# The shift as a 129th column of the samples' products in the first mixer, its sums of squares in two steps, and four of its squares on VectorE

**Profiler page.** The page is one execution under the profiler, slowest core; times in us unless marked ns, Lnnn a source line. Parts: engine busy times, 40 slices in busy tenths (PEclk is TensorE's granted clock), DMA queues, the critical chain, the costliest instruction groups (busy, mean ns, idle before and its releaser), DMA issues.

```text
span 1465.3 us, 27106 instructions; the slowest of 8 cores (1461.3 to 1465.3 us)
## 1 busy us (share of the span) xinstructions
PE 1403.6 (96%) x9219; PEld 738.2 (50%) x9374; DVE 1050.5 (72%) x1114; ACT 788.1 (54%) x966; POOL 331.0 (23%) x780
## 2 busy tenths in 40 slices
PE   3989999999999999999999999999999999999996
PEld 2544544455555444444566655445555544444444
DVE  4757677586797877689746456667769876777996
ACT  2365355484565638466626515546647564655553
POOL 3312211132222213222113002112212221222220
PEclk9999999999999999999999999999999999999998
DMA  9986894579575545565546535355444445445723
GB/s 213 226 164 92 122 155 73 91 127 176 99 123 94 91 72 100 90 110 98 95 85 104 89 59 87 64 92 90 77 81 83 75 80 85 73 72 99 165 55 116
DMA packets 62252, 151.72 MB, mean 104 GB/s; under 512 B 12962, under 2 KB 27938, under 8 KB 61604
## 3 DMA queue, kind: packets, MB, share of 16 engines
q0 software_dynamic: 34272, 124.53, 51.6%
q1 hardware_dynamic: 27844, 25.44, 5.8%
HBM read 252.42 MB, written 17.85 MB: 184 GB/s over the span
## 4 chain that ended last, share of the span: by engine, by line
PE 80%; DVE 7%; issue 5%; ACT 4%; DMA 3%; POOL 1%; DVEq 0%; ACTq 0%; POOLq 0%; SPq 0%
PE pp L769 74%; PE ps L769 7%; DVE Y L1617 2%; ACT Y L1234 1%; DMA wsl<-w_in 1%; ACT hb L1234 1%; DMA wsl<-w_ada 1%; DVE bg L1617 1%; ACT E L1234 1%; DVE Y L1620 1%; DMA xa<-xp 1%; ACT ha L1234 1%; DVE xa L1617 0%; DVE R L1620 0%; POOL R L2209 0%
## 5 line engine op out<-in xcount | busy, mean ns | idle before, releaser
L1617 DVE SCALAR_TENSOR_TENSOR Y<-E,par_t,Y 128x1184 f32<-128x1184 f32 (+1 forms) x368 | 502.3, 1366 | 210.2 <-ACT Y L1234 157.3
L769 PE MATMUL pp<-R,wsl 128*128 128x512 bf16 (+2 forms) x1881 | 416.7, 375 | 2.5
L769 PE MATMUL pp<-ha,wsl 128*128 128x512 bf16 (+1 forms) x1776 | 414.1, 381 | 4.0 <-issue 0.5
L769 PE MATMUL pp<-hb,wsl 128*128 128x512 bf16 x1751 | 394.1, 380 | 6.1 <-ACT hb L1234 1.9
L1234 ACT ACTIVATE E<-pp 128x1024 f32<-128x1024 f32 x188 | 191.8, 1021 | 290.6 <-PE pp L769 286.0
L769 PEld LDWEIGHTS pp<-R,wsl 128*128 128x128 bf16 x1928 | 184.9, 98 | 211.3 <-issue 0.6
L769 PEld LDWEIGHTS pp<-hb,wsl 128*128 128x128 bf16 x1792 | 173.4, 98 | 212.7 <-issue 9.3
L769 PEld LDWEIGHTS pp<-ha,wsl 128*128 128x128 bf16 x1840 | 175.0, 98 | 190.9 <-issue 8.0
L1234 ACT ACTIVATE Y<-E,par_t 128x1184 f32<-128x1184 f32 (+1 forms) x184 | 240.5, 1307 | 55.6 <-DVE R L1620 26.1
L2209 POOL COPY cffn<-E 128x2 f32<-128x2 f32 x176 | 86.8, 493 | 451.3 <-ACT E L1234 451.3
L1620 DVE TENSOR_TENSOR R<-Y 128x1184 bf16<-128x1184 f32 (+1 forms) x86 | 112.2, 1304 | 5.4 <-ACT Y L1234 5.3
(11 more groups left out here) (150 smaller groups left out, 976.8 us busy)
## 6 DMA issues: line engine op xcount, KB each, us to landing
wsl<-ffn_up POOLq DMA_DIRECT2D x88, 512.0 KB, 6.1
wsl<-w_ada POOLq DMA_DIRECT2D x43, 512.0 KB, 7.5
wsl<-ffn_down POOLq DMA_DIRECT2D x32, 448.0 KB, 5.8
wsl<-w_in POOLq DMA_DIRECT2D x16, 512.0 KB, 14.8
wsl<-w_out POOLq DMA_DIRECT2D x16, 512.0 KB, 6.4
wsl<-ffn_down POOLq DMA_DIRECT2D x16, 512.0 KB, 5.8
wsl<-w_uv POOLq DMA_DIRECT2D x16, 512.0 KB, 6.6
o_ffn_s<-E SPq DMA_DIRECT2D x88, 80.0 KB, 4.8
```

What stands on the lines that cost most here:

```text
L769: last = e.matmul(out, lhsT=l, rhs=r, start=start and i == 0, stop=stop and i == len(terms) - 1)
L1617: return e.scalar_tensor_tensor(out=out, in0=in0, scalar=scalar, in1=in1, op0=op0, op1=op1)
```

**Timings so far.**

| | before |
|---|---|
| time, median of 3 | 1468.35 us |
| the profiled execution's own time | 1466.87 us |
| its span, slowest core | 1465.3 us (cores 1461.3 to 1465.3) |
| TensorE (PE) busy | 1403.6 us, 96% |
| VectorE (DVE) busy | 1050.5 us, 72% |
| ScalarE (ACT) busy | 788.1 us, 54% |
| chain that ended last | PE 80%, DVE 7%, issue 5%, ACT 4%, DMA 3% |
| granted TensorE clock, by core | 0.991 to 0.995 |
| TensorE busy from 59.50 to 75.00 us | 12.30 of 15.50 us, clock 0.89 |
| from 84.00 to 95.00 us | 9.13 of 11.00 us, clock 0.84 |
| from 95.00 to 104.00 us | 6.31 of 9.00 us, clock 0.81 |
| from 104.00 to 121.00 us | 14.85 of 17.00 us, clock 1.00 |

**Task.**

```python
mod = silu(c) @ w_ada[l] + b_ada[l]                  # shift, scale, gate, twice
h = rmsnorm(x, norm_mix[l]) * (1 + sc1) + sh1
proj = h @ w_in0[e]                                  # layer 0: pooling A | short conv x, B, C
ya = pool_mixer(a, ...)                              # trailing means of 2, 4, 8, 16 rows minus a, then a map
yc = causal_dwconv(cg * xin, ..., sconv_w, sconv_b)  # width 3
x = x + g1 * (concat([ya, bg * yc]) @ w_out0)
```

**Patch.**

- The shift of the prompt is written as column 1152 of `ha` (rows of `ha` grow from 1152 to 1154 elements), right behind the samples' 128 columns. A product of the samples with a bias has 129 columns in place of 128 and eight one-column products beside it. For block 0 this takes over x, c, b and the next x; only the four pooling biases are still made by one-column products, in a bank that now comes after the samples' c and x.
- The third pooling map moves ahead of the samples' products.
- The ones-products of the second half's squares are in two steps ("sums", "sums1") at calls 7 and 8; split moves to call 9, trans to 10, where bcast and rcopy already were; the "ap" steps move one call earlier.
- Four of the second half's squares (blocks 4 to 7 of its last 512 tokens) move from ScalarE to VectorE.
- ScalarE reads the samples' b out of its bank before it starts the convolution's first tap (`conv_init`) in place of after it. Two small tables move into the storage of another.

```diff
@@ -28,6 +28,7 @@
 GATE_AT = {1: 8, 3: 9}
+SUMS_IN_TWO = ('m0A',)
 STAGES = ("m0A", "m0B", "f0A", "f0B", "m1A", "m1B", "f1A", "f1B")
@@ -42,8 +43,8 @@
 SQ_AT = (0, 1, 4, 4, 5, 5, 5, 6)
-CH_AT = (7, 8, 9, 10, 10)
-AP_AT = (11, 11, 12, 12, 13, 13, 14, 14, 14, 15)
+CH_AT = (7, 8, 9, 10, 10, 10)
+AP_AT = (10, 10, 11, 11, 12, 12, 13, 13, 13, 14)
 
@@ -55,7 +56,7 @@
 SQ_M0 = [("sq", ti, k) for ti in range(2) for k in (4, 6, 0, 2)]
-NORM_AT = {"m0A": list(zip(SQ_AT, SQ_M0)) + list(zip(CH_AT, ("sums", "split", "trans", "bcast", "rcopy"))) + list(zip(AP_AT, AP_STEPS)),
+NORM_AT = {"m0A": list(zip(SQ_AT, SQ_M0)) + list(zip(CH_AT, ("sums", "sums1", "split", "trans", "bcast", "rcopy"))) + list(zip(AP_AT, AP_STEPS)),
            "f0A": FFN_B, "f0B": FFN_A, "f1A": FFN_B,
@@ -230,15 +231,14 @@
         pl.pair(("x", s, 1))
-        pl.single(("bias", 0))
-        for key in (("x", s, 0), ("c", s, 0), ("PS", s), ("b", s, 0), ("x", s, 1)):
+        pl.pair(("S2b", s, 2))
+        for key in (("x", s, 0), ("c", s, 0), ("x", s, 1), ("bias", 0), ("PS", s), ("b", s, 0)):
             pl.single(key)
         pl.done(("in0", s, 0), "ps", ("PS", s))
         pl.done(("in0", s, 1), "ps", ("PS", s))
         pl.done(("in0", s, 2), "ps", ("c", s, 0))
-        pl.done(("in0", s, 3), "ps", ("x", s, 1))
+        pl.done(("in0", s, 3), "ps", ("b", s, 0))
         pl.tick()
-        pl.pair(("S2b", s, 2))
         for n in range(1, 9):
@@ -454,7 +454,7 @@
     xb_t = sb("xb", [128, 2, 8, 512])
-    ha_t = sb("ha", [128, 8, 1152], BF16)
+    ha_t = sb("ha", [128, 8, 1154], BF16)
     hb_t = sb("hb", [128, 8, 1024], BF16)
@@ -651,7 +649,7 @@
         SQ0[s], RS0[s], BW0[s], HS0[s], HA0[s] = sq, rs, bw, hs, 8 + bw
-        sq += (8 if s in SQ_DVE else 16) + (1 if NST[s] == 0 else 0)
+        sq += (8 if s in SQ_DVE else 12 if s == "m0A" else 16) + (1 if NST[s] == 0 else 0)
         rs += 1
@@ -832,6 +830,21 @@
 
+        def sums_rest(s, st, out, full):
+            if s in SQ_DVE:
+                e.wait_ge(sqd_made, 8 * SI[s] + 16)
+                if st == 0:
+                    e.wait_ge(sq_made, SQ0[s] + 9)
+            elif s == "m0A":
+                e.wait_ge(sq_made, SQ0[s] + 12)
+                e.wait_ge(sqh_made, 4)
+            else:
+                e.wait_ge(sq_made, SQ0[s] + (17 if st == 0 else 16))
+            last = sums(out, st, 1)
+            if st == 0:
+                last = sums(out, st, 2)
+            last.then_inc(full, 1)
+
         def feed(s, f):
@@ -839,17 +852,11 @@
                     e.wait_ge(sq_made, SQ0[s] + (14 if s == "m0B" else 8))
-                    last = sums(out, st, 0)
-                    if s in SQ_DVE:
-                        e.wait_ge(sqd_made, 8 * SI[s] + 16)
-                        if st == 0:
-                            e.wait_ge(sq_made, SQ0[s] + 9)
-                    else:
-                        e.wait_ge(sq_made, SQ0[s] + (17 if st == 0 else 16))
-                    last = sums(out, st, 1)
-                    if st == 0:
-                        last = sums(out, st, 2)
-                    last.then_inc(full, 1)
+                    sums(out, st, 0)
+                    if s not in SUMS_IN_TWO:
+                        sums_rest(s, st, out, full)
+                elif x == "sums1":
+                    sums_rest(s, st, bank_of(("sums", s))[0], ps_full[pl.ps[("sums", s)] % 2])
                 elif x == "trans":
@@ -921,7 +928,7 @@
         def bias_terms(out, slot, half):
-            return gemm(out, [(wap(slot, k, half), shb_ap[:, k:k + 1]) for k in range(8)])
+            return gemm(out, [(wap(slot, k, half), ha_t[:, k, 1152:1153]) for k in range(8)])
 
@@ -934,7 +941,7 @@
                 out, full = single(key)
-                h_samp(out, slot, half).then_inc(full, 1)
+                gemm(out[:, 0:129], [(wap(slot, k, half), ha_t[:, k, 1024:1153]) for k in range(8)]).then_inc(full, 1)
 
@@ -955,32 +962,28 @@
             ada(0, 3)
-            pp, full = pair(("x", s, 1))
-            h_half(0, slots[3], 1, pp, 0)
-            out, one = single(("bias", 0))
+            main(("x", s, 1), slots[3], 1)
+            pool_map(s, 2, wp_ap)
             e.wait_ge(shb_made, 1)
-            for j in range(8):
-                last = bias_terms(out[:, j:j + 1], slots[j // 2], j % 2)
-            last.then_inc(one, 1)
-            h_half(0, slots[3], 1, pp, 1).then_inc(full, 1)
             e.wait_ge(hs_made, 1)
             samp(("x", s, 0), slots[2], 0)
             samp(("c", s, 0), slots[2], 1)
+            samp(("x", s, 1), slots[3], 1)
+            out, one = single(("bias", 0))
+            for j in range(4):
+                last = bias_terms(out[:, j:j + 1], slots[j // 2], j % 2)
+            last.then_inc(one, 1)
             out, full = single(("PS", s))
             for g in range(4):
                 last = h_samp(out, slots[g // 2], g % 2, g * 128)
             last.then_inc(full, 1)
             samp(("b", s, 0), slots[3], 0)
-            samp(("x", s, 1), slots[3], 1)
-            pool_map(s, 2, wp_ap)
             for n in range(1, 9):
                 i, w, nm = 1 + n // 3, n % 3, "xcb"[n % 3]
                 b, half = conv_at(i, w)
                 if half == 0:
                     slots[b] = piece(("in0", s, b))
-                out, one = single((nm, s, i))
-                h_samp(out, slots[b], half)
-                bias_terms(out[:, 128:129], slots[b], half).then_inc(one, 1)
+                samp((nm, s, i), slots[b], half)
                 pp, full = pair((nm, s, i))
@@ -1264,7 +1267,7 @@
                     _, ti, k0 = x
-                    if ti == 1 and s in SQ_DVE:
+                    if ti == 1 and (s in SQ_DVE or s == "m0A" and k0 >= 4):
                         continue
@@ -1328,17 +1331,6 @@
             map_out(s, 1)
-            e.wait_ge(*bank_read(("bias", 0)))
-            e.wait_ge(*freed(("x", s, 0)))
-            act(bgs[1][:, 0:1024], bgs[1][:, 0:1024], AF.Identity, bias=bias(4)).then_inc(xfix_made, 1)
-            evict_samp(bgs[1][:, 1024:1152], ("x", s, 0), flat=True)
-            e.wait_ge(d_made, 3)
-            e.wait_ge(cp_made, 3)
-            evict(E[2][:, 0:1024], ("x", s, 1), AF.Identity, bias=bias(7))
-            bank, free = bank_of(("PS", s))
-            e.wait_ge(*full_of("ps", ("PS", s)))
-            act(ext4[:, :, :, 15:23], bank[:, :].rearrange("p (g b s) -> p g b s", g=4, s=8), AF.Copy).then_inc(free, 1)
-            evict_samp(bgs[0][:, 1024:1152], ("b", s, 0), flat=True)
             own_ab = [0]
@@ -1347,9 +1339,24 @@
 
+            bias_out(("x", s, 0), 4)
+            evict_samp(bgs[1][:, 1024:1152], ("x", s, 0), flat=True)
+            e.wait_ge(*freed(("x", s, 0)))
+            e.wait_ge(ab_made, own_ab[0])
+            act(bgs[1][:, 0:1024], bgs[1][:, 0:1024], AF.Identity, bias=bias(4)).then_inc(xfix_made, 1)
+            e.wait_ge(d_made, 3)
+            e.wait_ge(cp_made, 3)
+            bias_out(("x", s, 1), 7)
+            evict_samp(E[2][:, 1024:1152], ("x", s, 1), flat=True)
+            e.wait_ge(ab_made, own_ab[0])
+            evict(E[2][:, 0:1024], ("x", s, 1), AF.Identity, bias=bias(7))
+            map_out(s, 2)
+            bank, free = bank_of(("PS", s))
+            e.wait_ge(*full_of("ps", ("PS", s)))
+            act(ext4[:, :, :, 15:23], bank[:, :].rearrange("p (g b s) -> p g b s", g=4, s=8), AF.Copy).then_inc(free, 1)
+            bias_out(("b", s, 0), 6)
+            evict_samp(bgs[0][:, 1024:1152], ("b", s, 0), flat=True)
             conv_init(s, 0)
-            evict_samp(E[2][:, 1024:1152], ("x", s, 1), flat=True)
-            map_out(s, 2)
             for n in range(1, 9):
@@ -1366,7 +1373,6 @@
                         map_out(s, 3)
-                    conv_init(s, i)
                 else:
@@ -1376,6 +1382,7 @@
                     evict_samp(bgs[i % 2][:, 1024:1152], ("b", s, i), flat=True)
+                    conv_init(s, i)
                     evict(bgs[i % 2][:, 0:1024], ("b", s, i))
@@ -1708,7 +1715,12 @@
                     _, ti, k0 = x
-                    if ti == 1 and s in SQ_DVE:
+                    if ti == 1 and s == "m0A" and k0 >= 4:
+                        e.wait_ge(x_in[3], 16)
+                        for k in (k0, k0 + 1):
+                            stt(H[st][:, k, 512:1024], xseg(st, k, 512, 512), 1.0 / D, xseg(st, k, 512, 512), ALU.mult,
+                                ALU.mult).then_inc(sqh_made, 1)
+                    elif ti == 1 and s in SQ_DVE:
                         e.wait_ge(*freed(("un",) + CARRY[s] + (k0 // 2, 1)))
@@ -1900,16 +1912,18 @@
                     e.wait_ge(*bank_read(("ada", 0, 2)))
-                    e.tensor_copy(out=shb_ap, in_=mod_t[:, 0:8, 0]).then_inc(shb_made, 1)
+                    e.tensor_copy(out=ha_t[:, :, 1152], in_=mod_t[:, 0:8, 0]).then_inc(shb_made, 1)
                     samp_apply_b(0)
-                elif step == 2:
-                    bias_in(("bias", 0), 0, 8)
 
             pool_diff(s, 3, shift_in)
```

(16 more changed lines are left out.)

**Estimate beforehand.** TensorE, busy 96% of the span with 80% of the chain of waits, sets the end. Gains of 7.5 us, 9.2 with the eight groups, less 5.8 given back, leave about 3.4 us: 1464.9 us, range 1461 to 1469.

**Outcome.** Change in run time: +0.27%.

The changed kernel takes 1472.85 us (median of seven runs) against 1468.60 us for the kernel before on the same chip: ratio 1.0027, 95% interval 1.0017 to 1.0037. One run of each kernel fell into a state in which cores are granted a lower clock (1660.29 and 1675.35 us); the ratio leaves such runs out. The profiled execution took 1473.22 us, its span 1471.7 us on the slowest core (1465.9 to 1471.7 us), where the cores of before had 1461.3 to 1465.3 us.

What follows compares the result with a forecast made beforehand.

Steps and rivals of the forecast that it cites:

- Net: 9.2 less 5.8, about 3.4 us: TensorE between about 60 and 121 us: 9.2 us of removed work, waits and low clock, less 5.8 us given back.
- The terms given back: Up to 1 us at the pooling biases, about 3 and 0.8 us waits at trans and bcast, some 1 us of clock.
- a wait of 2.9 us for the bank of the samples' c: Pooling biases wait until VectorE frees that bank, about 71 us; with lower clock, this stretch is up to 1 us worse.
- The waits and the work that I took off: TensorE: one-column products of 0.9 and 1.7 us removed, waits of 1.8 us at 85.98 and 2.35 us at 97.43 removed.
- The clock that I wanted back: Behind the wait at 85.98 us, 15 products took 5.30 us at low clock; 2.0 us more to gain.
- A slow clock behind the sums: Behind the removed wait at 97.43 us, an estimated 1.3 us of low clock to gain, by its shorter run.
- The norm's order: Split behind the convolution's taps on VectorE, trans and bcast at one call: TensorE waits about 3 and 0.8 us.
- The strongest way to the other side: Late split, joined trans and bcast delay second half's apply; next stage no earlier than 121 us, near 1471.5 us; slower: 0.14.

**Why the prediction was wrong.**

The forecast was 1464.9 us (1461 to 1469); the measured time is 1472.85 us. The main cause is a wait that the forecast did not have. A store of block 0's convolution samples to memory holds a buffer that VectorE wants to write until it has landed. VectorE therefore can't empty the PSUM bank of block 2's c samples, and TensorE, which wants this bank for block 2's b samples, waits 4.8 us for it (median of the cores 5.0 us). It then runs 16 products in 5.10 us that take 3.62 us at full clock. With that store issued ahead of four pooling stores, and nothing else changed, the kernel took 1466.61 us, 6.2 us less.

- **The step that failed** is "Net: 9.2 less 5.8, about 3.4 us": it let all that TensorE gains along the way arrive at the start of the next stage. In the kernel before, the bank of block 2's c came free at 100.3 us on core 0 and TensorE asked for it at 101.4 us, and on the seven other cores TensorE took it within 0.15 us or waited up to 0.40 us. So what was gained ahead of this point was worth 1 us on one core and next to nothing on seven. The trace of before showed it, as 14.15 us of GpSimd waiting for the store and 7.17 us of VectorE waiting for GpSimd, and the forecast has no term for either. The terms given back add up to 5.8 us (1, 3, 0.8 and 1); that is their full sum and not the mean that I called it.
- **The pooling biases' bank was seen, but not what hangs on it.** The four pooling biases now come behind the samples' c and x, and I gave them a wait of 2.9 us for the bank of the samples' c, up to 1 us worse in all. The wait was 2.76 us. But the 80 products behind it ran at a granted clock of 0.50 and took 6.33 us (72 of them take 3.20 us on a core where the clock was full), and the pooling samples behind them were read 3.1 us later in the median of the cores. The store that holds the buffer stands behind the four pooling stores, and was issued at 80.7 in place of 77.4 us. So the change both brought TensorE earlier and let the bank come free later, by 2.3 us in the median. With the biases' bank alone put back ahead of the samples' x and c the kernel took 1469.39 us, 3.5 us less.
- **The waits and the work that I took off are off.** The 1.81 us at 85.98 us, where TensorE waited for the samples' bank, and the one-column products beside the samples' are gone (129 columns cost 0.61 to 0.62 us for eight, 128 cost 0.61), and of 2.35 us in front of the sums of squares 0.48 us are left.
- **The clock that I wanted back was read from one core.** I counted 2.0 us for a low clock behind the wait at 85.98 us, from 15 products in 5.30 us on core 0. On the seven other cores of the same execution 15 or 16 products behind that wait (1.61 to 1.82 us) took 3.61 us, which is full clock, so on these there was nothing to win. A slow clock behind the sums, sized at 1.3 us, was there on every core (seven or eight products in 2.83 to 3.58 us, where eight at full clock take 1.89), but on seven cores the held bank came free only when these products were done, so this time couldn't arrive while the store held the bank.
- **The norm's order was sized rightly but judged against nothing.** I gave back 3 and 0.8 us for the late split and for the transposition and the broadcast at one point. With the store out of the way these waits are 2.63 and 0.72 us. What I didn't count is that the old order seems to cost more beside the other changes: with the store first, the old steps took 1468.36 us and the new ones 1466.61 us, by ratios whose intervals just overlap. With the store in the way, the norm's order made no difference that can be measured (1472.47 us with the old steps).
- **The strongest way to the other side**, named as the norm's late chain at 1471.5 us, had the right end, a next stage that starts later, but the wrong cause: with the norm's steps put back alone the kernel took 1472.47 us, which isn't told apart from 1472.85.
- **What I gained where nothing holds it:** with the store first the change is at 0.9988 of before (0.9979 to 0.9998), and with the pooling biases first as well at 0.9975 (0.9964 to 0.9986), 4.2 us. The gain on TensorE that I forecast is there, hidden behind a transfer. That 1463.89 us lies near the 1464.9 us of the forecast is luck: it is another kernel, with two edits more, and the sum behind the forecast had the clock of one core in it. The kernel before gained nothing measurable from the store's move (0.9995, 0.9984 to 1.0005), since it had 0.40 us at most to lose there; it is the change that made the hold cost 5 us.

Two smaller parts of the loss aren't told apart. The next stage began with 32 products in 8.6 to 8.8 us on five cores and 7.07 us on the rest, by a slow clock behind its wait of 2.4 us; before, all cores took 7.07 us behind 2.0 us, and with the store first seven did. And the cores reached the point at about 62 us 0.8 us later than before. The kernels of the experiments reached it 0.1 to 0.8 us later too. The largest of these was the kernel before with only its store moved, an edit that acts behind this point, so this looks like spread between executions, but no run isolates it.

The Trainium skill, "DMA: Bandwidth & Descriptors", section "Queues, rings and completion order", says that each transfer engine takes packets in turn from the queue rows that have work, and that a transfer's semaphore write lands only after that engine's earlier writes. The traces are in line with it: an 80 KB store took 21.09 us while the transfer engines were busy all the time (share 1.03 from 79 to 98 us), and at most 14.2 us when it was issued ahead of the four pooling stores (share 1.00 there). Which part of the 21.09 us is the turn-taking and which the four stores ahead is not shown.

The Trainium skill, "TensorE: Matmul & The Clock Gate", section "Wait — 56ns, not 53.3ns?", says that matmuls never start less than about 25 ns apart, however few columns they have. The trace agrees: 64 one-column products took 1.74 us, 27 ns each. Put beside the samples' products as a 129th column, the same work costs at most 0.01 us for eight.

**What to carry to other kernels.**

Before you count a removed wait as gained, follow the engine to the next places where it takes a buffer, and read when each would have been free: the gain goes no further than the first one that is just in time. Read this on every core: the one core whose rows the forecast used had 1 us to spare, and the seven others had none. The same holds for a low clock, which behind one of the waits here was on one core of eight. A long idle time of another engine that ends on a store is such a place, even where nobody on the critical path waits for it yet. In a queue that issues in order, put the store whose landing frees a buffer ahead of stores that nobody waits for, and when a product is put into another bank, look at which reads and stores behind that bank it puts off.

**What the runs showed of the hardware.**

A wait can cost more than its length, and unevenly. Behind 2.76 us of idle time TensorE was granted half its clock (1.2 of 2.4 GHz) for about 6 us on four cores, though it was busy the whole time, for a part of that on two, and full clock on another core behind the same wait. The windows of the kernel after on core 7 (stretch, its length, busy us of PE, PEld, DVE, ACT, POOL, then the granted clock, DMA share, GB/s):

```profile
66.50:73.00 6.50, 1.97 (x29) 1.50 (x29) 5.83 (x11) 3.74 (x7) 0.00 (x0) 0.97 1.09 216
73.00:79.00 6.00, 5.99 (x80) 5.75 (x80) 1.93 (x3) 1.33 (x4) 1.39 (x4) 0.50 0.98 300
79.00:98.20 19.20, 18.42 (x161) 9.52 (x158) 15.06 (x22) 13.22 (x25) 3.85 (x8) 0.99 1.03 185
98.20:107.00 8.80, 4.06 (x17) 2.01 (x18) 4.07 (x6) 1.74 (x3) 2.75 (x2) 0.61 0.31 63
```

The same products on core 4 of the same execution, behind the same wait:

```profile
72.19 3.20 PE L767 MATMUL ps<-ha,wsl 128*128 128x1 bf16 x72 [2.76 <-DVE E L1627]
```

The landing of a small store is the other surprise: 80 KB, 21.09 us from issue to landing, behind four stores and beside the weights' transfers.
